# Row-wise products on unsplit fp32 weights, as two column tiles of 64, with a larger ring

## The chip, the cores and the metric

The program runs on all 8 cores of one Trainium2 chip. Every core runs the same instructions on its own share of the tokens. The metric is the device time of the slowest core in microseconds (us); the median over several executions is compared. A profile shows one execution on its slowest core.

## The reference

One step of a decoder layer with a prompt of 256 tokens and 8 sequences of 8 sampled tokens, each with 2048 cached positions in pages of 128. All values are fp32. `D_MODEL` is 2048, `D_FF` 5632. Cut to the products with weights:

```python
h = rms_norm(x, norm_mix_pre[l])
u = h @ w_in[l]
hq, hf, hi, hgate, dq, dk, dv, g_hg, g_da = jnp.split(u, IN_SPLIT_POINTS, axis=-1)
...
o, s_new = hgrn2_recurrence(...)                   # gated linear recurrence over the tokens
y_hg = (...) @ w_branch_hg[l]
...
o_da = diff_attend(q, k_all, v_all, q_pos, k_pos, rel_bias_table, lam)   # own keys and cached pages
y_da = o_da.reshape(b, L, DA_WIDTH) @ w_branch_da[l]
mixed = (jax.nn.sigmoid(g_hg) * y_hg + jax.nn.sigmoid(g_da) * y_da) @ w_out[l]
x = x + rms_norm(mixed, norm_mix_post[l])
h = rms_norm(x, norm_ffn_pre[l])
gate, up = jnp.split(h @ w_ffn_up[l], 2, axis=-1)
ffn = (jax.nn.silu(gate) * up) @ w_ffn_down[l]
x = x + rms_norm(ffn, norm_ffn_post[l])
```

## The kernel before, in words

Each core owns 40 tokens (`ROWS`: 32 of the prompt, one sampled sequence of 8). What it needs for its own tokens alone it computes **row-wise**: the tokens are the stationary operand of the matmul and the weights stream through as the moving one. For keys, values and the recurrence's inputs (sets `K0` to `I1`, `COLS_SETS`) it needs 264 tokens (`T`) and computes **column-wise**: the weights are stationary, the tokens move.

Every core reads all weights. They come as 504 granules of 128 x 1024 fp32 (512 KB), one DMA each, issued by SP in the order of the list `STREAM` (L366 to L369). The list also holds 16 pages of cached keys and 16 of cached values, which POOL fetches by indirect DMA (L455), at most `PAGE_SEMS` = 6 pages ahead of PE. The order is: the 64 granules of the column sets, into which the row granules of the sets dq, hq, hgate, ghg0, ghg1 and gda0 and the key pages are woven by the table `WOVEN`; then gda1 with the value pages; then, all row-wise, hg, da, out, the eleven sets up0 to up10 of the FFN, down1 and down0. Up to the end of I1 these are 64 column granules, 93 row granules and 16 key pages; a row granule follows a column granule 57 times, and a column granule follows a row granule 41 times with no page between.

A granule lies in a slot of a ring (`raw`): 10 slots first, 6 more (`WIDE`) after the column sets, 6 more (`EXTRA`) from da1. ACT makes a copy of it rounded to fp32r (`w_hi`, L475), DVE the rest (`w_lo`, L742), each into one of `BUFS` = 4 buffers. The slot is free for the next DMA when DVE is done (`lo_ready`, L298); the buffers are free when PE has used them (`used`). On PE a column granule is 24 matmuls of 264 columns (L1126: x_hi with w_hi, x_lo with w_hi, x_hi with w_lo). A row granule is 4 matmuls of 512 columns (L1156): the stationary operand (`pack_a`, `pack_b` or `hid`) has 104 columns, the 40 tokens' rounded part at 0 and their rest at 64, once with `w_hi` and once with `w_lo`, for each half of the granule into a bank of its own. So the result stands in two groups of 40 rows, which ACT (`lo_rows`) and DVE (`add_rows`, L760) bring together at the end of a set. The set down0 has 6 matmuls with 40 columns (L1137), whose sums need no such step.

What ACT and DVE do besides is placed by hand between the splits: `split.upto(n)` in their programs makes the splits up to granule n, and what follows it in the program runs then. PE's program has `run_to` and `run_through` in the same way. Other lines that are named below: L1187, PE, scores and products with cached pages, in column tiles of 32; L1258, PE, the recurrence's products, in tiles of 32; L1440, PE, the norms' gains spread over the rows; L377, SP, the store of the result; h_s, the store of the recurrence's states.

Of the kernel before, what the change touches and what calls it, by code (L numbers as in the profile page):

```python
# [17 lines left out]
ALU = mybir.AluOpType  # L18
# [24 lines left out]
PACK = LO_AT + ROWS  # L43
HALF = D_MODEL // 2
# [63 lines left out]
RING, WIDE, EXTRA, BUFS = 10, 6, 6, 4  # L108
STAGES = {PLACE["w", "I1", 7] + RING + 1: WIDE, PLACE["w", "da1", 1]: EXTRA}
# [6 lines left out]

PAGE_SEMS = 6
PREVIOUS, USE = [], []
_last, _uses = {}, {}
for _i, _s in enumerate(SLOT):  # L120
    PREVIOUS.append(_last.get(_s))
    USE.append(_uses.get(_s, 0))
    _last[_s] = _i
    if STREAM[_i][0] == "w":
        _uses[_s] = USE[-1] + 1
# [12 lines left out]
def build(nc, w_stream, xT, x_pair, ck, cv, st, pt, g_pre, g_rows, hgw, lbl, lamv, table, c_ident, c_hot, c_pair,  # L138
          c_pick_s, c_pick_p, c_map, c_part, c_past, c_causal, c_rows, y, k_T, v_T, h_p, h_s):
    with ExitStack() as ctx:  # L140
# [33 lines left out]
        ss_rows = sb("ss_rows", [P, 1])  # L174
# [8 lines left out]
        mix = ExitStack()  # L183
        x_lo = sb("x_lo", [P, KT, T], F32R, mix)
# [75 lines left out]
        raw += [sb(f"raw{j}", [P, 1024]) for j in range(RING, RING + WIDE + EXTRA)]  # L260
        hid = sb("hid", [P, FT, PACK], F32R)
# [7 lines left out]
        ss_end = sb("ss_end", [P, 2])  # L269
# [10 lines left out]
        landed = [sem(f"landed{j}") for j in range(RING + WIDE + EXTRA)]  # L280
# [7 lines left out]
        def slot_free(eng, i):  # L288
# [24 lines left out]
        MIXER_LEFT = (("o_hi", 2), ("o_lo", 2), ("states_stored", 32), ("kv_stored", 48))  # L313

        def pieces(n):

            return [slice(0, 512), slice(512, 1024)] if n == len(WEIGHTS) - 1 else [slice(0, 1024)]

        class Splitter:


            def __init__(self, one):
                self.one, self.n = one, 0

# [12 lines left out]
        GAIN_BANK = (4, 4, 2)
        FREE = {"dq": [("xs_hi", 1), ("xs_lo", 1)], "hq": [("dq_out", 1)], "hgate": [("hq_out", 1)], "ghg0": [("hgate_out", 1)],
# [1249 lines left out]
```

## Time and profile before

| | |
|---|---|
| median of 3 runs | 920.43 us (919.39 to 922.62) |
| profiled execution, span of its slowest core | 917.0 us |
| spans of the eight cores in it | 908.9 to 917.0 us |
| moved by DMA, mean rate | 289.29 MB, 315 GB/s |
| PE busy | 798.9 us (87%) |
| DVE busy | 738.0 us (80%) |
| ACT busy | 608.2 us (66%) |
| POOL busy | 89.9 us (10%) |

The profiled execution is known by its span alone, from the first to the last instruction of its slowest core; it is 2.4 us under the fastest of the three runs and 3.4 us under their median. The profile shows, for one core, when each instruction ran and what released it. A busy share is a mean over stages which have different limits, so it doesn't say which engine bounds the kernel. PEclk is the clock that was granted to TensorE in a stretch, 1.00 for 2.4 GHz and 0.50 for 1.2 GHz.

### The profile page before, as it was taken

How to read it: one execution, taken by the hardware profiler on the slowest of the kernel's cores; microseconds unless marked ns; L12 is line 12 of the kernel's file. 1: busy time of each engine (PE TensorE's matmuls, PEld its weight loads, DVE VectorE, ACT ScalarE, POOL GpSimd, SP SyncE). 2: the span in 40 equal slices, each digit the busy share in tenths (PEclk: the TensorE clock that was granted, in tenths of full speed). 3: DMA queues.
4: the chain of work that ended last, by engine and by line, in shares of the span. 5: the costliest groups of instructions: out<-in, count | busy, mean ns of one | idle time of the engine just before them, and what ended most of it. 6: DMA issues, size and time to landing. Idle time of an engine off the chain costs nothing.

```text
span 917.0 us, 11610 instructions; the slowest of 8 cores (908.9 to 917.0 us)
## 1 busy us (share of the span) xinstructions
PE 798.9 (87%) x4408; PEld 550.2 (60%) x4408; DVE 738.0 (80%) x755; ACT 608.2 (66%) x672; POOL 89.9 (10%) x92
## 2 busy tenths in 40 slices
PE   4699899999999999967798788888878778977997
PEld 4688789888988887644454455544444434433443
DVE  6886877788677876439999799999888888877877
ACT  4465666566566675437588687877767767766865
POOL 6704002210010033200000000000000000000000
PEclk9899899999999999968899798998888998899999
DMA  8899988999989999599999999999999999999995
GB/s 256 228 339 285 336 284 274 321 342 320 333 284 308 345 315 347 210 317 321 339 326 339 328 339 322 344 314 350 323 345 326 343 320 349 325 341 324 339 329 192
DMA packets 80816, 289.29 MB, mean 315 GB/s; under 512 B 10097, under 2 KB 10193, under 8 KB 80758
## 3 DMA queue, kind: packets, MB, share of 16 engines
q1 hardware_dynamic: 73640, 266.77, 87.8%
q0 software_dynamic: 7120, 21.77, 7.9%
q8 instruction: 35, 0.57, 0.3%
q14 instruction: 21, 0.17, 0.1%
HBM read 285.91 MB, written 2.57 MB: 315 GB/s over the span
## 4 chain that ended last, share of the span: by engine, by line
PE 38%; DMA 30%; DVE 22%; ACT 5%; issue 2%; SPq 1%; POOL 0%; DVEq 0%; ACTq 0%; POOLq 0%
DMA raw<-w_stream 29%; PE ps L1126 17%; DVE w_lo L742 16%; PE ps L1156 13%; ACT w_hi L475 4%; DVE x_lo L783 2%; DMA raw<-cv,page_at 2%; SPq L369 1%; PE ps L1137 1%; DVE gu L760 1%; PE ps L1172 1%; PE ps L1373 1%; PE ps L1187 1%; PE ps L1227 1%; ACT junk L498 0%
## 5 line engine op out<-in xcount | busy, mean ns | idle before, releaser
L742 DVE TENSOR_TENSOR w_lo<-raw,w_hi 128x1024 fp32r<-128x1024 f32 (+1 forms) x505 | 597.3, 1223 | 150.4 <-ACT w_hi L475 146.6
L475 ACT ACTIVATE w_hi<-raw 128x1024 fp32r<-128x1024 f32 (+1 forms) x505 | 513.7, 1052 | 215.2 <-PE ps L1126 91.8
L1156 PE MATMUL ps<-w_lo,pack_b 128*104 128x512 f32 x416 | 155.9, 460 | 27.6 <-DVE w_lo L742 26.2
L1156 PE MATMUL ps<-w_hi,pack_b 128*104 128x512 f32 x416 | 150.9, 447 | 22.9 <-ACT w_hi L475 22.1
L1126 PE MATMUL ps<-x_hi,w_hi 128*128 128x264 f32 x512 | 134.3, 297 | 15.4 <-ACT w_hi L475 10.4
L1126 PE MATMUL ps<-x_lo,w_hi 128*128 128x264 f32 x512 | 130.8, 289 | 0.0
L1156 PEld LDWEIGHTS ps<-w_lo,pack_b 128*104 128x104 f32 x416 | 72.2, 193 | 89.7 <-DVE w_lo L742 70.5
L1126 PEld LDWEIGHTS ps<-x_hi,w_hi 128*128 128x128 f32 x512 | 99.2, 194 | 23.4 <-ACT w_hi L475 13.6
L1156 PEld LDWEIGHTS ps<-w_hi,pack_b 128*104 128x104 f32 x416 | 76.0, 191 | 60.6 <-ACT w_hi L475 29.6
L1126 PEld LDWEIGHTS ps<-x_lo,w_hi 128*128 128x128 f32 x512 | 99.4, 194 | 1.3
L1156 PE MATMUL ps<-w_lo,pack_a 128*104 128x512 f32 x288 | 93.8, 407 | 5.4 <-DVE w_lo L742 5.3
L1156 PE MATMUL ps<-w_hi,pack_a 128*104 128x512 f32 x288 | 93.2, 405 | 3.3 <-ACT w_hi L475 2.5
L1126 PE MATMUL ps<-x_hi,w_lo 128*128 128x264 f32 x512 | 74.9, 290 | 5.0 <-DVE w_lo L742 5.0
L1126 PEld LDWEIGHTS ps<-x_hi,w_lo 128*128 128x128 f32 x512 | 68.6, 194 | 5.4 <-DVE w_lo L742 5.4
L1156 PEld LDWEIGHTS ps<-w_lo,pack_a 128*104 128x104 f32 x288 | 47.1, 171 | 31.8 <-DVE w_lo L742 16.4
L1156 PEld LDWEIGHTS ps<-w_hi,pack_a 128*104 128x104 f32 x288 | 44.6, 170 | 16.6 <-ACT w_hi L475 4.6
L1137 PE MATMUL ps<-w_hi,hid 128*40 128x512 f32 x176 | 49.2, 401 | 2.9 <-ACT w_hi L475 2.8
L1156 PE MATMUL ps<-w_lo,hid 128*104 128x512 f32 x88 | 32.5, 451 | 11.6 <-DVE w_lo L742 11.0
L1137 PEld LDWEIGHTS ps<-w_hi,hid 128*40 128x40 f32 x176 | 20.0, 116 | 25.0 <-ACT w_hi L475 4.9
L1156 PE MATMUL ps<-w_hi,hid 128*104 128x512 f32 x88 | 29.9, 422 | 2.6 <-ACT w_hi L475 2.5
L455 POOL DMA_INDIRECT raw<-ck,page_at x16 | 20.5, 1278 | 111.5 <-DVE w_lo L742 102.8
L1156 PEld LDWEIGHTS ps<-w_lo,hid 128*104 128x104 f32 x88 | 12.1, 176 | 31.1 <-DVE w_lo L742 30.5
(276 smaller groups left out, 537.3 us busy)
## 6 DMA issues: line engine op xcount, KB each, us to landing
raw<-w_stream SPq DMA_DIRECT2D x504, 512.0 KB, 18.1
x_raw<-xT SPq DMA_DIRECT2D x3, 528.0 KB, 14.5
bias_rows<-bias_vec POOLq DMA_DIRECT2D x1, 848.0 KB, 11.8
x_raw<-xT SPq DMA_DIRECT2D x2, 264.0 KB, 6.4
s<-st POOLq DMA_DIRECT2D x1, 512.0 KB, 14.3
h_p<-s_in POOLq DMA_DIRECT2D x1, 512.0 KB, 9.2
h_s<-s POOLq DMA_DIRECT2D x1, 512.0 KB, 11.1
bias_p<-bias_rows POOLq DMA_DIRECT2D x4, 112.0 KB, 9.2
```

The lines of the kernel that those rows point to most:

```text
L369: sp.dma_start(raw[SLOT[i]][:, :], w_stream[NUMBER[item]]).then_inc(landed[SLOT[i]], 16)
L455: pool.indirect_dma_start(raw[SLOT[i]][:, :], None, ck if item[0] == "k" else cv, bass.IndirectOffsetOnAxis(ap=page_at[:, item[2]:item[2] ...
L475: act.activation(w_hi[n % BUFS][:, cols], slot[:, cols], ACT.Copy).then_inc(hi_ready, 1)
L742: dve.tensor_tensor(w_lo[n % BUFS][:, cols], raw[SLOT[PLACE[WEIGHTS[n]]]][:, cols], w_hi[n % BUFS][:, cols].bitcast(F32), ALU.subtract).th ...
L760: done(dve.tensor_tensor(dst.rearrange("p (b n) -> p b n", b=2), ps[half, bank:bank + 2, :], lo_t[half, :].rearrange("p (b n) -> p b n", b ...
L783: ins = dve.scalar_tensor_tensor(x_lo[:, k, :], x_raw[:, k, :], g_cols[:, k:k + 1], x_hi[:, k, :].bitcast(F32), ALU.mult, ALU.subtract)
L1126: mm = pe.matmul(ps[:, m, 0:T], w[:, c, m, :], x[:, 2 * q + c, :], start=first, stop=last)
L1137: mm = pe.matmul(ps[0:ROWS, ROW_BANK[name] + b, :], hid[:, q, first:first + ROWS], w[:, 512 * b:512 * b + 512], start=q == 0 and w is hi_w ...
L1156: mm = pe.matmul(ps[0:PACK, bank + b, :], x[:, k0 + q, :], w[:, 512 * b:512 * b + 512], start=q == 0 and w is hi_w, stop=q == SETS[name] - ...
L1172: ins = pe.matmul(ps[32 * j:32 * j + 32, SCORE_BANKS[i // 4], i % 4 * PAGE:i % 4 * PAGE + PAGE], q_smp[:, h, :], slot[:, h * PAGE:h * PAGE ...
L1187: ins = pe.matmul(ps[32 * j:32 * j + 32, g, 0:DV], p_T[:, c, 32 * g:32 * g + 32], slot[:, h * DV:h * DV + DV], start=c == 0, stop=False)
L1227: ins = pe.transpose(ps[0:n, bank, m * P:m * P + P], stage[:, m, first:first + n], ident[:, :])
```

## The change

- A row granule isn't split any more. PE multiplies the fp32 values as they landed: two fp32 matmuls of 512 columns, one for each half of the granule, with the 40 tokens (padded to 64, `WIDE_X`) as the stationary operand. The two write to partitions 0 to 63 and 64 to 127 of one bank, so they are two column tiles of 64. ACT and DVE split the 64 column granules only, into 3 buffers each.
- The weights of a set are regrouped on the way in, so that the first half of each granule belongs to the left half of the model's channels and the second to the right half. The result then stands in rows 0 to 39 and 64 to 103 as later steps want it; `lo_rows`, `add_rows` and the splits of the tokens' rests go. In an up set the sigmoid and the products read PSUM directly.
- A slot with a row granule is free when PE is done with it (`used`), one with a column granule at `lo_ready` as before. Landing is counted in 20 semaphores (`LANDINGS`) by the granule's number instead of one for each slot, so that SP waits before a DMA until the one 20 granules earlier has landed.
- The ring has 13 slots, 12 more once the column sets are done (25, from gda1,7 on, in the memory of `w_hi`, `w_lo`, `x_lo` and `K_T`) and 9 more from out0,3 on (34), for which the attention's operands have to be turned (`o_in`) and the states and keys stored.

```diff
-RING, WIDE, EXTRA, BUFS = 10, 6, 6, 4
-STAGES = {PLACE["w", "I1", 7] + RING + 1: WIDE, PLACE["w", "da1", 1]: EXTRA}
+RING, WIDE, EXTRA, BUFS = 13, 12, 9, 3
+STAGES = {PLACE["w", "I1", 7] + RING + 1: WIDE, PLACE["w", "hg1", 2] + RING + WIDE: EXTRA}
...
+COLS = [n for n, item in enumerate(WEIGHTS) if item[1] in COLS_SETS]
+COL_AT = {n: c for c, n in enumerate(COLS)}
+CHUNKS = tuple(8 * (q // 4 % 2) + 4 * (q // 8) + q % 4 for q in range(KT))
 PAGE_SEMS = 6
-PREVIOUS, USE = [], []
-_last, _uses = {}, {}
+LANDINGS = 20
...
             item = STREAM[before]
-            if item[0] == "w":
-                eng.wait_ge(lo_ready, NUMBER[item] + 1)
+            if item[0] == "w" and item[1] in COLS_SETS:
+                eng.wait_ge(lo_ready, COL_AT[NUMBER[item]] + 1)
+            elif item[0] == "w":
+                eng.wait_ge(used, NUMBER[item] + 1)
             else:
                 eng.wait_ge(page_used, NUMBER[item] + 1)
 
         def has_landed(eng, item):
             i, n = PLACE[item], NUMBER[item]
             if item[0] == "w":
-                eng.wait_ge(landed[SLOT[i]], 16 * (USE[i] + 1))
+                eng.wait_ge(landed[n % LANDINGS], 16 * (n // LANDINGS + 1))
...
-        MIXER_LEFT = (("o_hi", 2), ("o_lo", 2), ("states_stored", 32), ("kv_stored", 48))
-
-        def pieces(n):
-
-            return [slice(0, 512), slice(512, 1024)] if n == len(WEIGHTS) - 1 else [slice(0, 1024)]
+        MIXER_LEFT = (("o_in", 2), ("states_stored", 32), ("kv_stored", 48))
...
-                    sp.dma_start(raw[SLOT[i]][:, :], w_stream[NUMBER[item]]).then_inc(landed[SLOT[i]], 16)
+                    n = NUMBER[item]
+                    if n >= LANDINGS:
+                        sp.wait_ge(landed[n % LANDINGS], 16 * (n // LANDINGS))
+                    sp.dma_start(raw[SLOT[i]][:, :], w_stream[n]).then_inc(landed[n % LANDINGS], 16)
...
-            def hi(n):
-                item = WEIGHTS[n]
-                slot = has_landed(act, item)
-                if n >= BUFS:
-                    act.wait_ge(used, n - BUFS + 1)
-                for cols in pieces(n):
-                    act.activation(w_hi[n % BUFS][:, cols], slot[:, cols], ACT.Copy).then_inc(hi_ready, 1)
+            def hi(c):
+                slot = has_landed(act, WEIGHTS[COLS[c]])
+                if c >= BUFS:
+                    act.wait_ge(used, COLS[c - BUFS] + 1)
+                act.activation(w_hi[c % BUFS][:, :], slot, ACT.Copy).then_inc(hi_ready, 1)
...
-                hi_w, lo_w = w_hi[n % BUFS], w_lo[n % BUFS]
                 if name in COLS_SETS:
+                    c_n = COL_AT[n]
+                    hi_w, lo_w = w_hi[c_n % BUFS], w_lo[c_n % BUFS]
...
-                elif name == LAST:
-                    if q == 0:
-                        for event, count in FREE[name]:
-                            pe.wait_ge(sem(event), count)
-
...
-                    x, k0 = ROW_X.get(name, (pack_a, 0))
-                    bank = ROW_BANK.get(name, 4)
+                    x, k0 = ROW_X.get(name, (x_in, 0))
...
-                        pe.wait_ge(sem("hid_lo"), q // 4 + 1)
-                    for wait, w in ((hi_ready, hi_w), (lo_ready, lo_w)):
-                        pe.wait_ge(wait, n + 1)
-                        for b in range(2):
-                            mm = pe.matmul(ps[0:PACK, bank + b, :], x[:, k0 + q, :], w[:, 512 * b:512 * b + 512],
-                                           start=q == 0 and w is hi_w, stop=q == SETS[name] - 1 and w is lo_w)
+                        pe.wait_ge(sem("hid_in"), q // 4 + 1)
+                    slot = has_landed(pe, item)
+                    for b in range(2):
+                        mm = pe.matmul(ps[LO_AT * b:LO_AT * b + WIDE_X, ROW_BANK[name], :], x[:, k0 + q, :], slot[:, 512 * b:512 * b + 512],
+                                       start=q == 0, stop=q == SETS[name] - 1)
...
             for s in range(UP_SETS):
-                split.upto(end_of(f"up{s}") + 3)
-                if s:
-                    dve.wait_ge(sem("act_out"), s)
-                add_rows(gu[:, :], 0, ROW_BANK[f"up{s}"], 14 + s, "up_out")
-                dve.wait_ge(sem("up_out"), s + 1)
-                chain(dve.scalar_tensor_tensor(gu[:, 512:1024], gu[:, 512:1024], small2[0:ROWS, 4:5], gu[:, 0:512], ALU.mult, ALU.mult))
+                bank = ps[0:PACK, ROW_BANK[f"up{s}"], :]
+                dve.wait_ge(used, end_of(f"up{s}"))
                 dve.wait_ge(sem("up_sig"), s + 1)
+                chain(dve.scalar_tensor_tensor(gu[0:PACK, :], bank[:, 0:256], small2[0:PACK, 4:5], sig[0:PACK, :], ALU.mult, ALU.mult))
                 if s:
                     dve.wait_ge(sem("hid_T"), s)
-                done(dve.tensor_tensor(act_rows[:, :], gu[:, 512:1024], sig[:, :], ALU.mult), "act_out")
-                split.upto(end_of(f"up{s}") + 6)
-                hidden_lo(s)
-
-            split.upto(end_of("down1") + 3)
-            half = slice(LO_AT, PACK)
-            add_rows(x1w[half, :], 1, ROW_BANK["down1"], 14 + UP_SETS, "ffn_out")
-            split.upto(end_of("down1") + 6)
-            dve.wait_ge(sem("ffn_squared"), 1)
+                done(dve.tensor_tensor(act_rows[0:PACK, :], gu[0:PACK, :], bank[:, 256:512], ALU.mult), "act_out")
```

PE in the first stage, about 100 us in, around one row granule between two column granules (x_hi and x_lo are the tokens, pack_a the tokens' two parts side by side). Before:

```order
L1126 MATMUL ps<-x_hi,w_lo 128x264 [waits lo_ready]
L1126 MATMUL ps<-x_hi,w_lo 128x264 x7
L1156 MATMUL ps<-w_hi,pack_a 104x512 [waits hi_ready]
L1156 MATMUL ps<-w_hi,pack_a 104x512
L1156 MATMUL ps<-w_lo,pack_a 104x512 [waits lo_ready]
L1156 MATMUL ps<-w_lo,pack_a 104x512
L1126 MATMUL ps<-x_hi,w_hi 128x264 [waits hi_ready]
L1126 MATMUL ps<-x_lo,w_hi 128x264
```

The same place of the change, where x_in holds the tokens in fp32:

```order
L1026 MATMUL ps<-x_hi,w_lo 128x264 [waits lo_ready]
L1026 MATMUL ps<-x_hi,w_lo 128x264 x7
L1038 MATMUL ps<-raw,x_in 64x512 [waits landed8]
L1038 MATMUL ps<-raw,x_in 64x512
L1026 MATMUL ps<-x_hi,w_hi 128x264 [waits hi_ready]
L1026 MATMUL ps<-x_lo,w_hi 128x264
```

Four matmuls that wait for ACT and for DVE have become two that wait for the transfer alone; the column granules around them are as they were.

SP's queue from the last granules of the column sets into gda1, where the ring first grows. A wait for lo_ready is one for DVE's split, granule_used one for PE, page_used one for PE on a page, kv_stored one for the keys' and values' stores. Before:

```order
L369 DMA raw<-w_stream 128x1024 [waits lo_ready] x20
L369 DMA raw<-w_stream 128x1024 [waits kv_stored,granule_used] x3
L369 DMA raw<-w_stream 128x1024 [waits lo_ready] x8
L369 DMA raw<-w_stream 128x1024 [waits page_used]
L369 DMA raw<-w_stream 128x1024 [waits lo_ready]
L369 DMA raw<-w_stream 128x1024 [waits page_used]
L369 DMA raw<-w_stream 128x1024 [waits lo_ready]
```

The change, from the second new slot's granule on:

```order
L386 DMA raw<-w_stream 128x1024 [waits landed11,kv_stored,granule_used]
L386 DMA raw<-w_stream 128x1024 [waits landed12,kv_stored,granule_used]
L386 DMA raw<-w_stream 128x1024 [waits landed13,granule_used]
L386 DMA raw<-w_stream 128x1024 [waits landed14,granule_used]
L386 DMA raw<-w_stream 128x1024 [waits landed15,granule_used]
L386 DMA raw<-w_stream 128x1024 [waits landed16,page_used]
L386 DMA raw<-w_stream 128x1024 [waits landed17,granule_used]
L386 DMA raw<-w_stream 128x1024 [waits landed18,page_used]
```

Each DMA now also waits for a landing, and where it waited for DVE's split it waits for PE's use of the granule.

## Rows read from the trace of the kernel before

**Rows 1.** Page: its head, the DMA's sum, the chain by engine.
```profile
span 917.0 us, 11610 instructions; the slowest of 8 cores (908.9 to 917.0 us)
...
DMA packets 80816, 289.29 MB, mean 315 GB/s; under 512 B 10097, under 2 KB 10193, under 8 KB 80758
...
PE 38%; DMA 30%; DVE 22%; ACT 5%; issue 2%; SPq 1%; POOL 0%; DVEq 0%; ACTq 0%; POOLq 0%
```

**Rows 2.** Windows: stretch, length, busy PE, PEld, DVE, ACT, POOL; clock, DMA share, GB/s.
```profile
50.00:125.00 75.00, 71.91 (x489) 62.00 (x488) 55.24 (x61) 41.86 (x43) 11.39 (x18) 0.95 1.01 322
125.00:175.00 50.00, 49.61 (x386) 42.85 (x386) 37.26 (x44) 31.76 (x38) 8.36 (x7) 1.00 0.87 279
...
250.00:300.00 50.00, 49.58 (x394) 42.85 (x393) 38.20 (x35) 33.78 (x36) 5.68 (x5) 1.00 0.93 295
300.00:332.00 32.00, 32.00 (x221) 28.62 (x220) 23.47 (x21) 21.94 (x24) 0.94 (x1) 1.00 1.01 335
...
362.00:387.00 25.00, 25.00 (x221) 14.93 (x220) 9.09 (x14) 9.59 (x21) 8.55 (x6) 1.00 0.61 225
...
450.00:900.00 450.00, 379.10 (x1338) 206.92 (x1338) 391.61 (x357) 333.89 (x349) 0.00 (x0) 0.91 1.00 334
```

**Rows 3.** Page, costliest groups: the two splits.
```profile
L742 DVE TENSOR_TENSOR w_lo<-raw,w_hi 128x1024 fp32r<-128x1024 f32 (+1 forms) x505 | 597.3, 1223 | 150.4 <-ACT w_hi L475 146.6
L475 ACT ACTIVATE w_hi<-raw 128x1024 fp32r<-128x1024 f32 (+1 forms) x505 | 513.7, 1052 | 215.2 <-PE ps L1126 91.8
```

**Rows 4.** Waits of PE, 50 to 332 us: total, times, longest.
```profile
PE ps L1156 <- DVE w_lo L742: 3.1, 3, 2.4
```

**Rows 5.** Windows of two more stretches, columns as in rows 2.
```profile
96.50:103.30 6.80, 5.74 (x24) 5.51 (x25) 6.48 (x11) 2.67 (x3) 0.00 (x0) 0.50 1.01 327
...
825.00:850.00 25.00, 17.84 (x60) 7.70 (x60) 17.57 (x15) 16.42 (x17) 0.00 (x0) 1.00 1.00 328
```

**Rows 6.** Timeline of PE, 510 to 525 us: start, duration, matmul, count.
```profile
517.44 0.62 PE L1156 MATMUL ps<-w_hi,pack_b 128*104 128x512 f32 x2
517.90 0.62 PE L1156 MATMUL ps<-w_lo,pack_b 128*104 128x512 f32 x2
```

**Rows 7.** Timeline of PE, 457 to 460 us: fp32 matmuls, then fp32r ones.
```profile
457.29 1.96 PE L1440 MATMUL ps<-g_halves,to_rows 2*104 2x512 f32 x4
459.17 0.71 PE L1156 MATMUL ps<-w_hi,pack_a 128*104 128x512 f32 x2
```

**Rows 8.** Timeline of PE, 112 to 114.3 us: column tiles of 32.
```profile
112.33 1.10 PE L1258 MATMUL ps<-K_T,sg_da 128*32 128x264 f32 x16
113.35 0.39 PE L1126 MATMUL ps<-x_hi,w_hi 128*128 128x264 f32 x1
```

**Rows 9.** Timeline of PE, from 347 us: from a row granule to a page.
```profile
347.10 0.62 PE L1156 MATMUL ps<-w_lo,pack_a 128*104 128x512 f32 x2
347.65 0.64 PE L1187 MATMUL ps<-raw,s_all 128*32 128x128 f32 x16
```

**Rows 10.** Chain of waits, 100 to 360 us: a column granule's step.
```profile
149.53 2.91 PE ps L1126 x24
```

**Rows 11.** Waits of SP's queue, 340 to 400 us: total, times, longest.
```profile
SPq L369 <- PE ps L1187: 33.5, 8, 13.5
```

**Rows 12.** Timeline of POOL: a value page's fetch and its wait.
```profile
381.55 3.06 POOL L455 DMA_INDIRECT raw<-cv,page_at  x1 [7.84 <-PE ps L1187]
```

**Rows 13.** DMA issues: the states' store, KB and us to landing.
```profile
h_s<-s POOLq DMA_DIRECT2D x1, 512.0 KB, 11.1
```

**Rows 14.** Timeline of the end: the last split, matmul and store.
```profile
906.72 1.16 ACT L475 ACTIVATE w_hi<-raw 128x512 fp32r<-128x512 f32 x2 [0.18 <-DMA raw<-w_stream]
...
910.12 0.39 PE L1137 MATMUL ps<-w_lo,hid 128*40 128x512 f32 x1
...
913.12 1.73 SPq L377 DMA_DIRECT2D y<-mixed  x4
```

More of the change, by code:

```diff
@@ L43 @@
 PACK = LO_AT + ROWS
+WIDE_X = 64
 HALF = D_MODEL // 2
@@ L257, in build @@
         mix.close()
-        raw += [sb(f"raw{j}", [P, 1024]) for j in range(RING, RING + WIDE + EXTRA)]
-        hid = sb("hid", [P, FT, PACK], F32R)
+        raw_extra = sb("raw2", [P, EXTRA, 1024])
+        raw += [raw_extra[:, j, :] for j in range(EXTRA)]
+        hid = sb("hid", [P, FT, WIDE_X])
         x_rows = sb("x_rows", [P, HALF])
@@ L343, in build, with cols @@
-        FREE.update({f"up{s}": [("up_out", s - 1)] for s in range(2, UP_SETS)})
-        HALVES = {"out0": ("m_hi", "m_lo"), "up0": ("h2_hi", "h2_lo")}
+                self.one, self.c = one, 0
+            def cols(self, c):
+                for c in range(self.c, min(c, len(COLS))):
+                    self.one(c)
+                    self.c = c + 1
+            def upto(self, n):
+                self.cols(sum(at < n - 3 for at in COLS) + 3)
+        ROW_SETS = [name for name in SETS if name not in COLS_SETS]
@@ L347, in da_views, with halves_view @@
+        FREE.update({f"up{s}": [("act_out", s - 1)] for s in range(2, UP_SETS)})
+        HALVES = {"out0": "m_in", "up0": "h2_in"}
+        def halves_view(bank, n):
+            bank = ps[:, bank, :]
+            return bass.AP(bank.tensor, bank.offset, [list(bank.ap[0]), [LO_AT, 2], [PACK, n], [1, ROWS]])
         def da_views(bank):
@@ L981, in states_after @@
                 done(ins, "states")
-            split.upto(end_of("gda1") + 3)
-            add_rows(sg_da[LO_AT:PACK, :], 1, 4, 7, "gate_out")
             states_after(0, s_in, OWN - 1)
@@ L1043, in _ @@
-            turned_lo(1, "m_hi", pack_a, "m_lo")
-            for b in range(2):
-                split.upto(end_of(f"out{b}") + 3)
-                half = slice(LO_AT * b, LO_AT * b + ROWS)
-                add_rows(mixed[half, :], b, ROW_BANK[f"out{b}"], 12 + b, "mixed_out")
             dve.wait_ge(sem("rows_landed"), 48)
             dve.wait_ge(sem("gain_kept"), 2)
+            for b in range(2):
+                cols = slice(512 * b, 512 * b + 512)
+                dve.wait_ge(sem("mixed_squared"), b + 1)
+                done(dve.tensor_tensor(x1w[0:PACK, cols], ps[0:PACK, ROW_BANK[f"out{b}"], :], w_rows[0:PACK, 0, cols], ALU.mult), "mixed_out")
@@ L1059, in _ @@
                 done(dve.tensor_tensor(x1w[0:PACK, cols], mixed[0:PACK, cols], w_rows[0:PACK, 1, cols], ALU.mult), "x1w")
-            for half in range(2):
-                turned_lo(half, "h2_hi", pack_b, "h2_lo")
             dve.wait_ge(sem("x1_root"), 1)
@@ L1237, in _ @@
             pe.wait_ge(sem("own_squared"), 1)
-            done(pe.matmul(ps[0:PACK, 6, 0:1], pair[0:PACK, :], ss_rows[0:PACK, :], start=True, stop=True), "own_ss")
+            done(pe.matmul(ps[0:PACK, 6, 0:1], pair[0:PACK, :], sums[0:PACK, 0:1], start=True, stop=True), "own_ss")
             pe.wait_ge(sem("x_root"), 1)
@@ L1427, in paired_sums @@
+            def paired_sums(befores, first, count, bank, event):
+                for before, n in befores:
                     pe.wait_ge(sem(before), n)
-                done(pe.matmul(ps[0:PACK, bank, 0:1], pair[0:PACK, :], ss_rows[0:PACK, :], start=True, stop=True), event)
+                for n in range(count):
+                    ins = pe.matmul(ps[0:PACK, bank, 0:1], pair[0:PACK, :], sums[0:PACK, first + n:first + n + 1], start=n == 0, stop=n == count - 1)
+                done(ins, event)
@@ L1469, in _ @@
             run_through(LAST)
-            pe.wait_ge(sem("ffn_squared"), 3)
-            for b in range(2):
-                ins = pe.matmul(ps[0:PACK, 4, 0:1], pair[0:PACK, :], ss_end[0:PACK, b:b + 1], start=b == 0, stop=b == 1)
-            done(ins, "ffn_ss")
+            paired_sums([("ffn_squared", 2)], 4, 2, 2, "ffn_ss")
 def bucket(dist):
```

394 lines of the change are left out of this document (146 added, 248 removed).

## The prediction

> **What bounds the kernel now.** I read the head of the page first, then stretches of time, then single instructions, then the end.
>
> The head of the page [rows 1] says that the core moves 289.29 MB in a span of 917.0 us and that the chain of work which ends last is shared by PE (38%), DMA (30%) and DVE (22%). So no one engine is the bound from end to end, and the stretches have to be looked at one by one [rows 2]. From 450 to 900 us the DMA engines are busy all the time and move 334 GB/s, while PE, DVE and ACT all have idle time: this part is bound by the weights' transfer. A granule of 0.524 MB takes 0.524 / 0.334 = 1.57 us there. In the first 330 us it is different. In 125 to 175 and in 250 to 300 PE is busy 49.6 of 50 us and the DMA falls to 279 and 295 GB/s: PE holds the ring full and transfers wait for slots. In 300 to 332 both run full. The third kind of stretch is 362 to 387: PE works 25.0 of 25 us on the end of the attention and only 225 GB/s come in.
>
> Transfers that did not run can't be fetched later, because the last 450 us run at the DMA's rate. So the time is read like this: each microsecond of DMA idleness taken out before 400 us shortens the span by about one, and nothing that DVE or ACT is spared after 400 us does, but for the tail behind the last granule. That bound has a floor: 289.29 MB at 334 GB/s are 866 us, and about 5 us of start and 8 us of tail come on top.
>
> **What is removed.** The splits of DVE and ACT [rows 3] fall from 505 to 64 each: 441 x 1.22 = 538 us of DVE and 441 x 1.05 = 463 us of ACT. After 400 us this lies beside the DMA and brings nothing by itself. In the first stage it counts only where PE waited for a split of a row granule: 3.1 us between 50 and 332 [rows 4], the longest of 2.4 us at 97.56, which was followed by 6.8 us at the granted clock 0.50 [rows 5], the lower of its two levels (1.2 GHz). PE did 5.74 us of work there, of which half would be saved at the upper level; I take 2.5. Bounds of both together: a gain of nothing (the DMA is full at 322 GB/s in 50 to 125, so that the gain may only wait for weights) and 5.6. I take 5.6, since the next stretch is held by PE.
>
> **What a row granule costs on PE.** Before: four fp32r matmuls, pairs that start 0.46 apart [rows 6], so 0.92. After: two fp32 matmuls of 64 rows. The trace has fp32 at 512 columns alone on the array: two of them are four instructions and last from 457.29 to the next start at 459.17, 1.88 with a change of shape at the end [rows 7], so about 0.43 to 0.47 for one of the four. If the two column tiles of 64 run one after the other the granule costs 4 x 0.43 = 1.72; if they run side by side, 0.86. Nothing of before runs two tiles of 64 on like operands, but four tiles of 32 do: eight fp32 matmuls of 264 columns are 16 instructions and take 1.02 us to the next start [rows 8]. One after the other they would take 16 x 264/512 x 0.43 = 3.5. So tiles of this kind do overlap, nearly fully, each with its own moving data; I take 0.86, and keep 1.72 for the range. Up to the end of I1 there are 93 row granules: 93 x (0.92 - 0.86) = 5.6 us less on PE.
>
> **What changing the shape costs.** Column granules use all 128 columns, row granules now two tiles of 64. By the stream's order, 57 times a row granule follows a column granule and 41 times a column granule follows a row granule with no page between (the 16 key pages have another tile shape already). The price: two matmuls start at 347.10, each is 0.23 apart, so the next would start at 347.56; the page's matmuls in tiles of 32 start at 347.65 [rows 9]. That is 0.09 for a change, and 98 x 0.09 = 8.8 us more on PE in the first stage. The Trainium skill (TensorEngine Tiling (Array Packing), Key Properties) says that a change of the tiling mode, not of the tile alone, drains the engine; this speaks against the change. The trace agrees that there is a price and that it is small. Were the drain as long as the modelled end of the last matmul behind its successor's due start (0.62 for the two, less 0.46), it would be 0.16, and 98 x 0.16 = 15.7 us; this is the upper bound.
>
> PE in the first stage: + 8.8 - 5.6 - 5.6 = 2.4 us less. A column granule stays at 2.91 [rows 10].
>
> **What the ring does.** Its slots were freed by DVE's split, up to four granules ahead of PE; now row slots are freed by PE itself. So 10 + 4 ahead of PE become 13, with nothing lost to a late DVE, and in the first stage that is a draw: I take a gain of 2 us, with bounds of 0 and 5 (three slots more at the start, where DVE comes late).
>
> In the hole at 362 to 387 the ring decides. 25 us at 225 instead of 334 GB/s are 8.2 us of lost transfers. SP stands there behind value pages whose slots PE has not read: 33.5 us of its waits between 340 and 400 [rows 11]. After the change 12 new slots open at gda1,7 (6 before), so SP may be 25 granules ahead of PE where it was 16 plus the split buffers. At 332 about 180 granules have landed and PE is at 173. By 381 the DMA at full rate lands 31 more, 211, and PE has passed about 200: a lead of 11 landed and some 10 in flight, inside 25. What stays is the limit of six value pages ahead: POOL waits 7.84 us for PE before the page issued at 381.55 [rows 12], and PE again waits for those last pages until about 400. SP can then be at 230 and the landed ones at 224, which is just enough. I take 7.0 of the 8.2, bounds 0 and 8.2. Next late would be the 9 slots that open at out0,3 and wait for the states' store: the transfer h_s<-s lands 11.1 us after its issue [rows 13]. Some 10 granules are in flight then, 15 us, so nothing is lost; without that cover it is up to 6 us.
>
> **After 400 us.** PE needs 0.86 for 1.57 us of DMA, even at the lower clock 1.72, and the 34 slots (20 in flight by the semaphores) smooth the rest. PE's activity for one granule stays as it was, and 825 to 850, with 60 matmuls (15 granules), had the granted clock 1.00 [rows 5]. Per set of 16 granules one pair of transposes, two DVE and two ACT operations remain, all beside the DMA.
>
> **The tail.** The last granule is there when ACT starts its split at 906.72, PE's last matmul starts at 910.12 and the span ends at 917.0 [rows 14]. After: landing, 0.86 and 0.4 of PE's end, and then the same sum, root, scaling and store, 6.5 us. 10.3 becomes 7.8; I take 2.5 less, bounds 1 and 3.
>
> **The sum**, against the profiled execution's 917.0 us: - 2.4 - 2.0 - 7.0 - 2.5 = 903.1. The median of the runs, 920.43, is 3.4 us above that span; I take the same around it: 906.5.
>
> **The rivals.**
> *The tiles of 64 do not overlap, or only partly (slower).* Place: the first stage, 93 row granules on PE. At 1.72 a granule they cost 80 us more there, and after 400 us PE at 1.72 is behind the DMA's 1.57, 328 x 0.15 = 49 us more: some 1030. If the second tile starts only behind the first tile's second pass, a lone granule costs 3 x 0.43 = 1.29; over 57 runs that is 25 us more, 931. The point that decides: the other gains are 19.5 us less 8.8, so at 0.92 + 10.7/93 = 1.03 a granule nothing is left. For it: no row shows two tiles of 64. Against it: the 16 instructions in 1.02 us, in which the tile also changes only from one matmul to the next. The Trainium skill (TensorE: Matmul & The Clock Gate, Part 3, The mechanism) states that matmuls start and end in program order; strictly taken that is the 1.29 case. The row of 16 instructions goes against so strict a reading.
>
> *The hole at 362 stays (little or no change).* PE is busy all 25 us of it and is not made faster there, and the page limit is untouched. Then 7 us go, and if the changes of shape cost 0.16, another 7: 906.5 + 7 = 913.5 to 920.5.
>
> *More than the hole goes (faster).* If the ring and not PE's own work kept the DMA down in 125 to 175 and 250 to 300 (8.2 and 5.8 us lost against 334), these go too: 906.5 - 14 = 892.5. Against it: PE was busy 49.6 of 50.
>
> *PE at the lower clock all through.* 49 us by the sum above, 955; against it, the stretch at 825.
>
> **How the numbers follow.** The forecast as summed, 896 to 913, 62%; hole stays, 913 to 924, 13%; more goes, 886 to 896, 11%; tiles do not overlap or the clock stays low, over 924, 14%. A measurement of this kernel tells about 0.3% from no change, 917.7 to 923.2. Half of the second case lies below that and almost half within: faster 0.80, same 0.06, slower 0.14. The range for 8 in 10 leaves out the slower case and the ends of the others: 890 to 921.
>
> **What would show it.** Right: matmuls on raw of 128*64 that start in pairs and 0.43 apart; DMA share 1.00 from 332 us on with no stretch at 225 GB/s; I1 ending near 330; DVE and ACT nearly idle after 420. Wrong: pairs 0.86 apart, a DMA share under 0.9 after 400, or a first stage that ends after 340.

## The result: 933.2 us, slower by 1.5%, and the profile after

The changed kernel takes 933.19 us (median of 4 runs, 931.3 to 936.3) against 919.91 of the kernel before on the same chip: a ratio of 1.0148 (95% interval 1.0116 to 1.018), 13.6 us on 920. The forecast was 906.5 us with a range of 890 to 921. In some executions of the experiments below the cores of one die were granted a lower clock and took some per cent longer; the times and ratios given are of the other executions.

The page of the changed kernel answers to [rows 1] and [rows 3]; L1038 are now the row granules' matmuls, L1026 the column granules', L700 and L490 the splits.

```profile
span 933.1 us, 10413 instructions; the slowest of 8 cores (919.2 to 933.1 us)
...
DMA 50%; PE 2%; DVE 0%; SPq 0%; ACT 0%; issue 0%; DVEq 0%
...
L1038 PE MATMUL ps<-raw,x_in 128*64 128x512 f32 x576 | 146.8, 611 | 12.2 <-DMA raw<-w_stream 12.1
...
L700 DVE TENSOR_TENSOR w_lo<-raw,w_hi 128x1024 fp32r<-128x1024 f32 x64 | 78.9, 1234 | 199.7 <-ACT w_hi L490 196.2
```

The splits fell from 505 to 64, as meant. The rest is told by stretches, with columns as in [rows 2] (length, busy PE, PEld, DVE, ACT, POOL, clock, DMA share, GB/s):

```profile
50.00:125.00 75.00, 67.18 (x432) 48.24 (x431) 24.17 (x35) 17.69 (x20) 11.39 (x18) 0.95 0.94 285
125.00:175.00 50.00, 49.95 (x384) 36.96 (x383) 18.98 (x27) 14.95 (x20) 6.14 (x6) 1.00 0.82 263
175.00:250.00 75.00, 68.29 (x544) 50.63 (x537) 34.88 (x64) 17.64 (x19) 8.17 (x8) 0.93 0.94 305
250.00:300.00 50.00, 48.23 (x361) 35.85 (x360) 13.46 (x12) 15.04 (x19) 5.22 (x5) 1.00 0.77 251
...
332.00:362.00 30.00, 30.00 (x203) 21.55 (x203) 7.79 (x9) 9.65 (x12) 4.18 (x5) 1.00 0.86 285
362.00:387.00 25.00, 25.00 (x232) 15.69 (x230) 4.08 (x9) 4.97 (x8) 5.25 (x6) 1.00 0.99 319
...
450.00:900.00 450.00, 322.97 (x1218) 68.73 (x1214) 18.08 (x36) 19.53 (x42) 0.00 (x0) 0.98 1.00 333
```

After 450 nothing is lost: 333 GB/s as before. The first stage lost: 285, 263, 305 and 251 GB/s where [rows 2] has 322, 279 and 295 for the first, second and fourth of these, and the kernel before had in the third:

```profile
175.00:250.00 75.00, 74.49 (x626) 65.46 (x626) 60.69 (x85) 43.57 (x50) 7.97 (x6) 1.00 0.99 335
```

The end of the last column granule moved. Its last matmuls, before and after:

```profile
330.93 1.13 PE L1126 MATMUL ps<-x_hi,w_lo 128*128 128x264 f32 x8
358.98 1.13 PE L1026 MATMUL ps<-x_hi,w_lo 128*128 128x264 f32 x8
```

So it ends at 360.1 us instead of 332.1: 28 us, of which the later stages win a part back. What took most of them stands in the waits of PE from 50 to 420 (total, times, longest), where [rows 4] had 3.1 us up to 332:

```profile
PE ps L1026 <- DVE K_T L722: 7.8, 2, 4.6
PE ps L1026 <- DVE stage L722: 7.7, 3, 3.3
PE ps L1026 <- DVE f_T L722: 3.9, 1, 3.9
PE ps L1069 <- DMA raw<-cv,page_at: 1.7, 1, 1.7
```

L722 is the step that copies a finished column set out of PSUM, scaled; the next set needs these banks. PE stood still for it six times, 19.4 us in all; the kernel before waited for it nowhere between 50 and 420. One of the six, on PE (start, duration, matmul, idle time before and what ended it):

```profile
95.81 3.65 PE L1038 MATMUL ps<-raw,x_in 128*64 128x512 f32 x16
104.02 0.59 PE L1026 MATMUL ps<-x_hi,w_hi 128*128 128x264 f32 x1 [4.56 <-DVE K_T L722]
104.41 0.42 PE L1026 MATMUL ps<-x_lo,w_hi 128*128 128x264 f32 x1
```

and on DVE in the same time:

```profile
98.83 1.23 DVE L700 TENSOR_TENSOR w_lo<-raw,w_hi 128x1024 fp32r<-128x1024 f32 x1 [2.24 <-ACT w_hi L490]
101.58 1.23 DVE L700 TENSOR_TENSOR w_lo<-raw,w_hi 128x1024 fp32r<-128x1024 f32 x1 [1.52 <-ACT w_hi L490]
102.72 1.25 DVE L722 TENSOR_TENSOR K_T<-ps,rs_bc 128x1056 f32<-128x1056 f32 x1
```

and on ACT:

```profile
100.49 1.06 ACT L490 ACTIVATE w_hi<-raw 128x1024 fp32r<-128x1024 f32 x1 [1.69 <-DMA raw<-w_stream]
```

The set K1 is finished at about 95.8, four row granules follow, and at 99.5 PE could begin F0. The copy could have started at 95.8. It started at 102.72, because DVE's program had the splits of F0's first three granules ahead of it; the third stands nine places behind the end of K1 in the stream, and ACT waited for its transfer until 100.49. The stall costs more than its length, as the next rows (windows) show: PE works at the granted clock 0.50, the lower of its two levels (1.2 GHz), for at least 5.2 us behind it, and the DMA's share falls to 0.75 after that. A PE that stands frees no slots, and SP's waits between 50 and 420 are mostly for PE (240.7 us for L1038 alone); in e1 below, without the stall, the share from 102 to 125 is 0.99.

```profile
95.50:104.00 8.50, 3.97 (x20) 1.23 (x18) 4.74 (x5) 2.11 (x2) 0.00 (x0) 0.95 1.01 346
104.00:109.20 5.20, 5.18 (x23) 5.18 (x24) 2.32 (x14) 0.00 (x0) 0.89 (x1) 0.50 0.99 342
109.20:125.00 15.80, 15.80 (x113) 11.17 (x112) 6.07 (x6) 5.82 (x7) 0.00 (x0) 0.97 0.75 262
```

The lines that put the splits there are a part of the change which the excerpt ahead of the prediction left out and the prediction did not reckon with. `upto(n)` in the programs of ACT and DVE used to make the splits of all granules numbered below n; a call with three granules past a set's end made the splits of three row granules. Now it counts column granules, and the three lie far ahead:

```diff
             def upto(self, n):
-                for n in range(self.n, min(n, len(WEIGHTS))):
-                    self.one(n)
-                    self.n = n + 1
+                self.cols(sum(at < n - 3 for at in COLS) + 3)
```

### The profile page after: what moved, and what is told of

The parts are those of the page before. It is cut to its first block, busy times and chain, and to the rows that moved or that the text cites. A ratio compares the mean times of both kernels' runs of the same rounds, so it can differ in the third digit from the quotient of the medians.

```text
span 933.1 us, 10413 instructions; the slowest of 8 cores (919.2 to 933.1 us)
## 1 busy us (share of the span) xinstructions
PE 745.8 (80%) x4276; PEld 354.3 (38%) x4276; DVE 179.0 (19%) x272; ACT 134.6 (14%) x202; POOL 79.9 (9%) x92
## 4 chain that ended last, share of the span: by engine, by line
DMA 50%; PE 2%; DVE 0%; SPq 0%; ACT 0%; issue 0%; DVEq 0%
DMA raw<-w_stream 49%; PE ps L1038 2%; DMA h_s<-s 1%; SPq L386 0%; ACT junk L504 0%; PE ps L1309 0%; DVE mixed L977 0%; DVE x1w L979 0%; DVE mixed L1003 0%; DVEq L142 0%; ACT small L693 0%; ACT small L661 0%; DVE small L1000 0%; DVE small L974 0%; SPq L385 0%
## 5 line engine op out<-in xcount | busy, mean ns | idle before, releaser
L1038 PE MATMUL ps<-raw,pack_b 128*64 128x512 f32 x832 | 220.6, 628 | 75.8 <-DMA raw<-w_stream 75.3
L1026 PE MATMUL ps<-x_hi,w_hi 128*128 128x264 f32 x512 | 140.6, 307 | 32.2 <-ACT w_hi L490 9.4
L1038 PE MATMUL ps<-raw,x_in 128*64 128x512 f32 x576 | 146.8, 611 | 12.2 <-DMA raw<-w_stream 12.1
L1038 PEld LDWEIGHTS ps<-raw,pack_b 128*64 128x64 f32 x832 | 47.0, 138 | 238.2 <-DMA raw<-w_stream 194.6
L1026 PE MATMUL ps<-x_lo,w_hi 128*128 128x264 f32 x512 | 134.1, 295 | 0.0
L1038 PE MATMUL ps<-raw,hid 128*64 128x512 f32 x352 | 94.9, 616 | 43.0 <-DMA raw<-w_stream 42.7
L1026 PEld LDWEIGHTS ps<-x_hi,w_hi 128*128 128x128 f32 x512 | 101.5, 198 | 61.0 <-ACT w_hi L490 18.8
L700 DVE TENSOR_TENSOR w_lo<-raw,w_hi 128x1024 fp32r<-128x1024 f32 x64 | 78.9, 1234 | 199.7 <-ACT w_hi L490 196.2
L1026 PEld LDWEIGHTS ps<-x_lo,w_hi 128*128 128x128 f32 x512 | 102.1, 199 | 0.0
L490 ACT ACTIVATE w_hi<-raw 128x1024 fp32r<-128x1024 f32 x64 | 67.6, 1057 | 236.7 <-PE ps L1026 147.0
L1026 PE MATMUL ps<-x_hi,w_lo 128*128 128x264 f32 x512 | 76.9, 295 | 7.8 <-DVE w_lo L700 7.8
L1026 PEld LDWEIGHTS ps<-x_hi,w_lo 128*128 128x128 f32 x512 | 70.7, 200 | 8.1 <-DVE w_lo L700 8.1
L1038 PEld LDWEIGHTS ps<-raw,hid 128*64 128x64 f32 x352 | 18.0, 134 | 119.2 <-DMA raw<-w_stream 89.4
L1038 PEld LDWEIGHTS ps<-raw,x_in 128*64 128x64 f32 x576 | 32.8, 136 | 72.2 <-DMA raw<-w_stream 34.6
L472 POOL DMA_INDIRECT raw<-ck,page_at x16 | 19.4, 1213 | 116.5 <-PE ps L1038 82.2
L472 POOL DMA_INDIRECT raw<-cv,page_at x16 | 15.1, 943 | 97.1 <-PE ps L1038 55.2
L739 DVE SCALAR_TENSOR_TENSOR x_lo<-x_raw,g_cols,x_hi 128x264 fp32r<-128x264 f32 x16 | 19.5, 1280 | 3.1 <-ACT x_hi L514 3.1
## 6 DMA issues: line engine op xcount, KB each, us to landing
x_raw<-xT SPq DMA_DIRECT2D x3, 528.0 KB, 13.6
```

The costliest lines, as they stand in the source:

```text
L472: pool.indirect_dma_start(raw[SLOT[i]][:, :], None, ck if item[0] == "k" else cv, bass.IndirectOffsetOnAxis(ap=page_at[:, item[2]:item[2] ...
L490: act.activation(w_hi[c % BUFS][:, :], slot, ACT.Copy).then_inc(hi_ready, 1)
L700: dve.tensor_tensor(w_lo[c % BUFS][:, :], raw[SLOT[PLACE[WEIGHTS[COLS[c]]]]], w_hi[c % BUFS][:, :].bitcast(F32), ALU.subtract).then_inc(lo ...
L739: ins = dve.scalar_tensor_tensor(x_lo[:, k, :], x_raw[:, k, :], g_cols[:, k:k + 1], x_hi[:, k, :].bitcast(F32), ALU.mult, ALU.subtract)
L1026: mm = pe.matmul(ps[:, m, 0:T], w[:, c, m, :], x[:, 2 * q + c, :], start=first, stop=last)
L1038: mm = pe.matmul(ps[LO_AT * b:LO_AT * b + WIDE_X, ROW_BANK[name], :], x[:, k0 + q, :], slot[:, 512 * b:512 * b + 512], start=q == 0, stop= ...
```

## The experiments

The kernels of one group below ran on one chip together with the kernel before; ratios are to that, with 95% intervals. Kernels of different groups, and the changed kernel, are compared by their ratios.

**First group: the order, the ring, the changes of shape.** The kernel before took 917.9 us.

e1_reach: the changed kernel with the old rule of `upto`.

```diff
-                self.cols(sum(at < n - 3 for at in COLS) + 3)
+                self.cols(sum(at < n for at in COLS))
```

> The changed kernel, but upto(n) splits only the column granules numbered below n, as before the change, where the change has three column granules more. Late-evacuation theory (DVE's copies of a column set out of PSUM, L722, stand in its program behind splits of column granules that are up to 8 granules away in the stream and have not landed): PE's waits for L722, 19.4 us between 50 and 420 in the changed kernel, fall under 4 us, I1 ends near 340 instead of 359.8, and the time falls from 933 by 15 to 20 us, to 913 to 918. Shape-change theory (PE pays 0.145 and 0.208 us for each of 57 and 41 changes of shape, 16.8 us, and that alone is what was lost): PE stays busy in place of waiting, I1 ends near 355, 929 to 933. Small-ring theory (13 slots that only PE frees let the transfers run too short a way ahead): the waits move from L722 to the landing of granules, 928 to 933.

Measured: 909.08 us, 0.9898 (0.9882 to 0.9913). One line gives back 0.025 of the time, 23 us, and the change is then faster than the kernel before. PE's waits between 50 and 420:

```profile
PE ps L1069 <- DMA raw<-cv,page_at: 5.8, 3, 2.5
PE ps L1026 <- PE ps L1054: 1.2, 4, 0.3
```

No wait for L722 is left. DVE around the same copy:

```profile
93.46 1.26 DVE L722 TENSOR_TENSOR K_T<-ps,rs_bc 128x1056 f32<-128x1056 f32 x1 [8.68 <-PE ps L1026]
...
96.06 2.36 DVE L700 TENSOR_TENSOR w_lo<-raw,w_hi 128x1024 fp32r<-128x1024 f32 x2
```

Now DVE waits for PE, and the splits come behind the copy. The last column granule's last matmuls:

```profile
332.80 1.13 PE L1026 MATMUL ps<-x_hi,w_lo 128*128 128x264 f32 x8
```

It ends at 333.9, 26.2 earlier than in the change. 19.4 of these are the waits; the rest lies in the lower clock behind them, as the windows from 50 us to this end show, first of the change, then of e1_reach:

```profile
50.00:360.10 310.10, 290.43 (x2108) 212.27 (x2107) 105.75 (x150) 79.90 (x94) 35.19 (x39) 0.97 0.89 284
50.00:333.90 283.90, 282.72 (x2111) 204.76 (x2111) 105.75 (x151) 77.88 (x92) 36.93 (x39) 1.00 0.96 310
```

For the same matmuls PE is busy 7.7 us longer where the granted clock has a mean of 0.97. The late-evacuation theory holds; if shapes alone or the ring alone had been the loss, the time would have stayed near 930.

e2_ring10: the changed kernel, its late copies kept, with three slots less.

```diff
-RING, WIDE, EXTRA, BUFS = 13, 12, 9, 3
+RING, WIDE, EXTRA, BUFS = 10, 12, 9, 3
```

> The changed kernel with 10 slots in place of 13 in the first stage (12 and 9 more later, as in the change). Small-ring theory: three slots are 3 x 1.57 = 4.7 us of transfers less ahead of PE at each of the seven stalls of the first stage, so 10 to 30 us more, 943 to 963. Late-evacuation theory: the granules that DVE has to split first land later still, each of seven evacuations by up to 4.7 us, so as much, 943 to 963, but with the waits at L722. Shape-change theory: PE is the bound, no more than 3 us.

Measured: 960.64 us, 1.0451 (1.0427 to 1.0476), by the ratios 28 us more than the change, at the same places:

```profile
PE ps L1026 <- DVE stage L722: 14.6, 3, 7.6
PE ps L1026 <- DVE K_T L722: 9.3, 2, 5.0
PE ps L1026 <- DVE f_T L722: 8.9, 1, 8.9
```

32.8 us instead of 19.4. These rows are of a core with a mean granted clock of 0.91; on the four cores with 0.96 the same waits come to 34 to 41 us. The granules that DVE has to split first come later with a shorter ring. By itself this run can't tell the ring's own price from that; e8 does.

e3_reach_pairs: as e1_reach, row granules woven in after every second column granule; for K1:

```diff
-"K1": (1, 2, 2, 2, 2, 0, 1, 4)
+"K1": (0, 3, 0, 4, 0, 2, 0, 5)
```

> As e1_reach, and the row granules of the first stage are woven in after every second column granule, so that the changes between column and row granules go from 57 and 41 to 29 and 21. Shape-change theory: 28 x 0.145 + 20 x 0.208 = 8.2 us less than e1_reach, since PE is the bound there. Late-evacuation theory without a price of shapes: the same as e1_reach within 2 us, or better by 1 to 2 us as each set ends with one row granule more to cover the evacuation. Small-ring theory: runs of up to five row granules pull the ring empty, no gain or 3 to 8 us more.

Measured: 904.17 us, 0.9853 (0.9836 to 0.987), 4 to 5 us less than e1_reach. The last column granule ends at 324.1 (323.00 and 1.14), 9.8 us earlier, of which the two row granules fewer that are ahead of it account for 1.7. So the changes of shape have a price in the first stage, where PE is busy all the time: some 8 us there, as the expectation had it, though only about half of that is left at the end.

e4_reach_ring15: as e1_reach, with 15 slots and two buffers.

```diff
-RING, WIDE, EXTRA, BUFS = 13, 12, 9, 3
+RING, WIDE, EXTRA, BUFS = 15, 10, 9, 2
```

> As e1_reach, with 15 slots in the first stage and two buffers for splits in place of three (the memory is the same; 10 and 9 slots more later, 34 in the end as before). Small-ring theory: 2 x 1.57 = 3.1 us more of transfers ahead of PE, 3 to 10 us less than e1_reach. Late-evacuation theory: no change within 2 us, or some us more because ACT may split only two column granules ahead of PE.

Measured: 906.9 us, 0.987 (0.9851 to 0.9889), 2 to 3 less than e1_reach. The intervals of the two overlap, so this is a hint rather than a finding.

**Second group: which engine, overlap and shape, hole, ring.** The kernel before took 922.0 us here.

e5_dve_reach: the old rule for DVE's program alone.

```diff
+                self.cols(sum(at < n - 3 * self.late for at in COLS) + 3 * self.late)
...
+            split = Splitter(hi, 1)
...
+            split = Splitter(lo, 0)
```

> As e1_reach, but only DVE's program is put back to splitting the column granules below n; ACT's keeps the change's three more. Theory that DVE's order alone delays the copies of L722: as e1_reach, 906 to 912. Rival (ACT's own steps, such as the roots and sigmoids, stand behind its late splits and hold PE as well): a part of the 24 us stays, 915 to 930, with waits of PE for something other than L722.

Measured: 913.26 us, 0.9893 (0.9862 to 0.9924), the same as e1_reach by its ratio, and PE has no wait for a step of DVE or ACT between 50 and 334. The loss was in DVE's order alone.

e6_whole_array: row granules of the first stage on the whole array; the kernel leaves out the wanted products of these sets. From its edit, cut to the operands:

```diff
+                        out = ps[:, ROW_BANK[name], :] if early else ps[LO_AT * b:LO_AT * b + WIDE_X, ROW_BANK[name], :]
+                        own = x[:, min(q, 14):min(q, 14) + 2, :].rearrange("p k t -> p (k t)") if early else x[:, k0 + q, :]
+                        mm = pe.matmul(out, own, slot[:, 512 * b:512 * b + 512],
```

> As e1_reach, but each matmul of a row granule up to gda0 is given 128 stationary columns (a second block of the tokens beside the first) and writes all 128 partitions, both halves into the same bank: the two run one after the other, on the whole array as the column granules do, and the results of the sets dq to gda0 are not the products wanted. Overlap theory: a granule costs 4 x 0.43 = 1.72 instead of 0.86, 93 x 0.86 = 80 us more, 980 to 995. Tile theory of the change of shape: starts from a column granule to a row granule are back at 0.12 (0.214 with the tiles of 64), since the tile's size no longer changes. Type theory (fp32 after fp32r is what costs): they stay at 0.21.

Measured: one execution, 976.99 us, span 975.2. First the changed kernel's timeline of PE around a lone row granule in tiles of 64, then this one's on the whole array.

```profile
112.97 1.01 PE L1026 MATMUL ps<-x_hi,w_lo 128*128 128x264 f32 x7
113.92 1.08 PE L1038 MATMUL ps<-raw,x_in 128*64 128x512 f32 x4
114.93 0.39 PE L1026 MATMUL ps<-x_hi,w_hi 128*128 128x264 f32 x1
115.16 0.28 PE L1026 MATMUL ps<-x_lo,w_hi 128*128 128x264 f32 x1
```

```profile
113.86 1.12 PE L1026 MATMUL ps<-x_hi,w_lo 128*128 128x264 f32 x8
114.83 1.88 PE L1041 MATMUL ps<-raw,x_in 128*128 128x512 f32 x4
116.14 0.68 PE L1026 MATMUL ps<-x_hi,w_hi 128*128 128x264 f32 x1
116.67 0.28 PE L1026 MATMUL ps<-x_lo,w_hi 128*128 128x264 f32 x1
```

On the whole array eight column matmuls take 114.83 - 113.86 = 0.97, 0.121 each, with no gap before the row granule, and from the row granule's start to the second column matmul are 116.67 - 114.83 = 1.84 = 4 x 0.429 + 0.12: going from fp32r to fp32 and back costs nothing. With tiles of 64 seven column matmuls end at 112.97 + 7 x 0.121 = 113.82, so the row granule starts 0.10 late; and from its start to the second column matmul are 1.24, where 2 x 0.43 + 0.12 = 0.98 would do: 0.26 more. The medians over the changed kernel's trace are 0.145 for the way into tiles of 64 (57 times; a later start and a slower first pair) and 0.208 for the way back (the 28 times that a column granule follows directly), 0.35 together. It is the shape of the tiles that is paid for, not the type. The time agrees: 93 x 0.86 = 80 us more passes, less 57 x 0.145 + 28 x 0.208 = 14.1 of changes, make 66 (63 if the other 13 ways back, which have a small product in between, cost as much), and the span is 64 longer than that of e5_dve_reach on the same chip (911.1).

e7_reach_wide6: as e1_reach, 6 slots open at gda1,7 instead of 12.

```diff
-RING, WIDE, EXTRA, BUFS = 13, 12, 9, 3
-STAGES = {PLACE["w", "I1", 7] + RING + 1: WIDE, PLACE["w", "hg1", 2] + RING + WIDE: EXTRA}
+RING, WIDE, EXTRA, BUFS = 13, 6, 9, 3
+STAGES = {PLACE["w", "I1", 7] + RING + 1: WIDE, PLACE["w", "hg1", 2] + RING + 12: EXTRA}
```

> As e1_reach, with 6 slots instead of 12 opening at gda1,7, as before the change; the last 9 open at the same granule. The prediction's step on the hole at the value pages (12 slots take 7 of 8.2 us): 5 to 8 us more than e1_reach, 914 to 918, with a stretch near 225 to 280 GB/s between 350 and 400. Rival (13 slots freed by PE in place of 10 freed by DVE were enough to fill the hole): within 2 us of e1_reach.

Measured: 919.28 us, 0.9964 (0.9942 to 0.9987), 0.0071 x 922 = 6.5 us more than e5_dve_reach of the same group. The hole is back, smaller than that of 225 GB/s in [rows 2]:

```profile
362.00:387.00 25.00, 25.00 (x236) 12.84 (x232) 2.23 (x7) 5.07 (x16) 4.90 (x6) 1.00 0.79 250
```

In e1_reach the same stretch, with PE as busy:

```profile
362.00:387.00 25.00, 25.00 (x231) 12.79 (x224) 2.23 (x7) 5.07 (x16) 5.66 (x6) 1.00 0.99 330
```

e8_reach_ring10: as e1_reach, with 10 slots in the first stage.

```diff
-RING, WIDE, EXTRA, BUFS = 13, 12, 9, 3
+RING, WIDE, EXTRA, BUFS = 10, 12, 9, 3
```

> As e1_reach, with 10 slots in the first stage instead of 13, now without the late evacuations. Small-ring theory (10 slots that PE frees hold little more than the transfers on their way): PE waits for landings, 10 to 30 us more than e1_reach, 919 to 939. Late-evacuation theory (the ring mattered in e2_ring10 only by delaying what DVE had to split first): within 5 us of e1_reach.

Measured: 918.93 us, 0.9959 (0.9944 to 0.9974), 6.1 us more than e5_dve_reach. That is between the two expectations: three slots are worth 6 us by themselves, and 28 us when copies stand behind granules that the ring brings late. The ring of the later stages is three slots smaller too, but from 362 to 387 the DMA's share is 1.00; what is lost is lost earlier (285 GB/s from 250 to 300, where e1_reach has 304).

**Third group: the best version, and how far ahead is too far.** The kernel before took 918.0 us.

e9_pairs_ring15 has the edits of e3 and e4; e10_fours_ring15 has the row granules behind every fourth column granule, for K1:

```diff
-"K1": (1, 2, 2, 2, 2, 0, 1, 4)
+"K1": (0, 0, 0, 7, 0, 0, 0, 7)
```

e11_one_ahead is the changed kernel with one column granule ahead:

```diff
-                self.cols(sum(at < n - 3 for at in COLS) + 3)
+                self.cols(sum(at < n - 3 for at in COLS) + 1)
```

> e3_reach_pairs and e4_reach_ring15 together. If both take idle time from the transfers of the first stage and the stage still has some left (0.95 and 0.93 of the DMA's time were used at 125 to 175 and 250 to 300 in e3), their gains over e1_reach, 5.1 and 2.3 us, add up: 902, 0.981 to 0.983 of the kernel before. If the transfers are full by then, nothing beyond e3: 904, 0.985.

> As e9, with the row granules woven in after every fourth column granule: changes between column and row granules 14 and 10 (29 and 21 in pairs), 15 x 0.145 + 11 x 0.208 = 4.5 us less on PE. Shape-change theory: up to 4 us less than e9, 898 to 901. Rival (PE takes 0.86 for a granule that lands in 1.57, so runs of 7 to 9 row granules pull 15 slots empty, and four column granules of 2.9 hold the transfers): PE waits for landings, 3 to 12 us more than e9.

> The changed kernel with upto(n) one column granule ahead in place of three. Late-evacuation theory: DVE then has to split one granule that stands four or five places behind the end of a set and lands while PE works on the row granules between, so that nearly all of the loss goes: 909 to 915, 0.989 to 0.995 of the kernel before. Rival (any column granule ahead of the copy holds it as long): a third or more of the 24 us stays, 917 to 933.

Measured: e9 902.36 us, 0.9824 (0.9806 to 0.9841); e10 900.36, 0.9805 (0.9786 to 0.9824); e11 909.23, 0.9906 (0.9883 to 0.9929). By the ratios the gains of e3 and e4 add up and fours are 2 us better still, though neighbouring intervals overlap. Runs of up to nine row granules don't empty 15 slots: between 50 and 332 PE waits for no landing in e10. One granule ahead costs nothing that can be measured; three cost 23 us. In e10 the transfers of the first stage are nearly full:

```profile
125.00:175.00 50.00, 49.67 (x415) 37.58 (x412) 22.26 (x35) 14.29 (x15) 12.72 (x11) 1.00 1.00 328
175.00:250.00 75.00, 74.46 (x607) 58.78 (x606) 32.15 (x49) 21.96 (x28) 6.00 (x6) 1.00 0.98 321
250.00:300.00 50.00, 49.67 (x403) 37.17 (x404) 17.69 (x17) 14.82 (x18) 0.95 (x1) 1.00 0.97 315
```

## Why the prediction was wrong, step by step

**The step that failed** is the one on the ring: "10 + 4 ahead of PE become 13, with nothing lost to a late DVE". A DVE with little work was taken for one that is never late. But its queue runs in order, and the change put splits of granules that had not landed ahead of the six copies on which PE waits: 19.4 us of waits and some 7 us of lower clock behind them, 23 us in the end (e1, e5) where the step had a gain of 2.0. The first stage ended at 360.1 us, past the 340 that the prediction itself had named as a sign of being wrong. No rival named the order on DVE: all of them asked how PE or the transfers would fare, none what stands ahead of what on DVE.

**The price of the shape** was a term of the right kind and too small: 0.09 for a change was read between row granules and pages, where only the gap in the starts was seen. Measured are 0.145 and 0.208. The changes that follow each other directly make 14.1 us instead of 8.8, and 16.8 if the 13 ways back that were not measured cost as much; the upper bound was 15.7. The later start of the new tiles, 0.09, is as forecast; the slower first matmuls behind it and the way back are the rest. The whole array keeps its mode in e6 and shows no price though the type changes; the changed kernel changes the mode and pays. The Trainium skill (TensorEngine Tiling (Array Packing), Key Properties) has a change of the tiling mode drain the engine; the trace agrees that a change of mode has a price.

**The overlap** was right. Four row granules in a run take 3.65 us with the last matmul's own 0.59 in it, so seven further steps of (3.65 - 0.59) / 7 = 0.44 for pairs of passes, 0.88 a granule; behind the slower first step, 0.48, each is 0.43, 0.86 a granule, and the two tiles' passes start 0.007 us apart. The rival without overlap gave 931 us for its partial form, near what was measured, and is wrong: a time that agrees shows no mechanism. Its break-even rests on a wrong sum (the other gains are 5.6 + 2.0 + 7.0 + 2.5 = 17.1, not 19.5, so it lies at 1.01 a granule); nothing else hangs on that. The full form is near what e6 measures in the first stage, 64 us.

**The hole** was right: 12 slots take 7.0 us by the sum, and some 6.5 by e7, though e7 has a 13-slot ring before it and not the old one. **The tail** too: in e1_reach PE starts the last granule at 900.64 and the span ends at 908.2, 7.6 us from a start that the landing released; 7.8 was said and 10.3 stood in [rows 14]. **The splits that went** brought what was said: e1 has no wait for a split between 50 and 420, and the clock from 50 to 125 is 1.00, where [rows 2] has 0.95. **After 400 us** the time is the DMA's, as said, with the clock at 0.98.

With DVE's order mended the sum can be judged as a whole: 903.1 with 5.3 to 8.0 more for the shapes are 908 to 911; e1_reach's span is 908.2. What the new ring is worth in the first stage against the old one, the 2.0 of the sum, no run shows by itself. Of the chances, too little stood on slower, since each rival was a price of an operation and none an order.

## What to carry to other kernels

When work is taken off an engine, the steps that are left on it move against each other: go through its queue row by row and ask of each step on which another engine waits what now stands ahead of it, and whether that has landed by then. A lead that is counted in items means something else when the items counted become rarer: three of all granules were three places of the stream, three column granules were nine. And where tile shapes alternate on PE, group the work by shape as far as the buffers allow.

## What the runs showed of the hardware

Two fp32 matmuls of 512 columns in column tiles of 64 run side by side, each with its own moving data, at 0.86 us for both; on the whole array two take 1.72 (e6). A change between the whole array and tiles of 64 costs 0.145 us on the way in and 0.208 on the way back, one between fp32r and fp32 on the whole array nothing that shows. Behind a stall of 4.56 us PE had the lower of its two clocks, 1.2 GHz (granted clock 0.50), for at least 5.2 us, while it worked 5.18 of them.
